# Latent attention's stages in another order, and stick-breaking's mask moved from TensorE to VectorE

## What was changed

TensorE's list now begins with the first queries (r, n), with the statistic of the queries (g) behind the first product; the keys (k) follow, then the scores of the first two heads, and only then the values (v) and the other queries. ScalarE and VectorE follow the same order: the root of the queries' statistic is taken in g, the latent keys and values are cut in c, the memory's halves are spread over four places (m), and the division d of heads 0 and 1 stands right behind their scores. The stream's slots follow. The memory has a buffer of its own, and its root is taken at the end of the stage. In stick-breaking the mask products are gone; VectorE scales all eight heads and adds the mask in the same operation.

```diff
-STREAM = [("in", 6), ("uk", 2), ("uv", 2), ("q", 5), ("wo", 8), ...
+STREAM = [("in", 6), ("qa", 3), ("uk", 2), ("uv", 2), ("qb", 2), ("wo", 8), ...
...
-MLA_PE = [("r", 0), ("n", 0), ("r", 1), ("n", 1), ("s", 0), ("n", 2), ("n", 3), ("s", 1), ("t", 0), ("t", 1), ("o", 0), ("o", 1),
+MLA_PE = [("r", 0), ("g", 0), ("n", 0), ("r", 1), ("n", 1), ("k", 0), ("k", 1), ("k", 2), ("k", 3), ("s", 0), ("v", 0), ("v", 1),
+          ("n", 2), ("n", 3), ("t", 0), ("t", 1), ("s", 1), ("o", 0), ("o", 1),
...
-MLA_ACT = [("r", 0), ("n", 0), ("r", 1), ("n", 1), ("e", 0), ("e", 1), ("n", 2), ("n", 3), ("t", 0), ("e", 2), ("t", 1), ("e", 3),
+MLA_ACT = [("r", 0), ("g", 0), ("c", 0), ("n", 0), ("r", 1), ("n", 1), ("m", 0), ("k", 0), ("k", 1), ("m", 1), ("k", 2), ("k", 3), ("m", 2), ("e", 0), ("e", 1),
+           ("v", 0), ("v", 1), ("m", 3), ("n", 2), ("n", 3), ("t", 0), ("t", 1), ("e", 2), ("e", 3),
...
-MLA_DVE = [("r", 0), ("n", 0), ("r", 1), ("n", 1), ("s", 0), ("n", 2), ("n", 3), ("d", 0), ("d", 1), ("s", 1), ("o", 0), ("o", 1),
+MLA_DVE = [("r", 0), ("g", 0), ("c", 0), ("n", 0), ("r", 1), ("n", 1), ("m", 0), ("k", 0), ("k", 1), ("m", 1), ("k", 2), ("k", 3), ("m", 2), ("s", 0), ("d", 0), ("d", 1),
+           ("v", 0), ("v", 1), ("m", 3), ("n", 2), ("n", 3), ("s", 1), ("o", 0), ("o", 1),
...
@@ TensorE, stick-breaking scores
-                    for bank, off in zip(banks, HALVES):
-                        mm(bank[:, first:first + queries.stop - queries.start], sbk[off, c, keys], sbq[off, c, queries], start=True, stop=False)
-                    for g, bank in enumerate(banks):
-                        last = mm(bank[:, first:first + P], C("ident"), C("notyet"), start=False, stop=True)
+                    for g, (bank, off) in enumerate(zip(banks, HALVES)):
+                        last = mm(bank[:, first:first + queries.stop - queries.start], sbk[off, c, keys], sbq[off, c, queries], start=True, stop=True)
...
@@ ScalarE, latent attention
-            act.wait_ge(sig("less_q_root"), 1)
...
+                elif kind == "g":
+                    act.wait_ge(sig("q_inverse"), 1)
+                    act_fn(of_tokens("q_root"), of_tokens("inverse", 4)[:, 2:4], ACT.Sqrt).then_inc(sig("q_roots"), 1)
+                elif kind == "k":
+                    if n % 2 == 0:
+                        cuts("uk", n // 2)
+                        act.wait_ge(sig("brow_stored"), 16)
+                        bank = wait_filled(act, ("mla", ("k", n)))
+                        drain(act_fn(kn[:, n, :], bank[:, :], ACT.Copy), ("mla", ("k", n)))
+                elif kind == "c":
+                    act.wait_ge(sig("ckv_ready"), 1)
+                    act_fn(ckvh[:, :, :], hraw, ACT.Copy).then_inc(sig("ckv_hi"), 1)
+                elif kind == "m":
+                    memory_high(n)
...
@@ ScalarE, stick-breaking: its sbz(0), sbz(2), sbz(4), sbz(6) go
-                act_fn(z8[:, h, 0:T], bank[:, 0:T], ACT.Copy, scale=hst[:, 0, 16 + h:17 + h])
-                drain(act_fn(z8[:, h, T:3 * P], bank[:, T:3 * P], ACT.Copy, scale=hst[:, 0, 24 + h:25 + h]), ("sbz", h))
...
@@ VectorE, stick-breaking
-                ts(z8[:, h, 0:T], bank[:, 0:T], hst[:, 0, 16 + h:17 + h], None, ALU.mult)
-                finish(ts(z8[:, h, T:3 * P], bank[:, T:3 * P], hst[:, 0, 24 + h:25 + h], None, ALU.mult), ("sbz", h))
+                stt(z8[:, h, 0:T], bank[:, 0:T], hst[:, 0, 16 + h:17 + h], C("notyet", T), ALU.mult, ALU.add)
+                finish(stt(z8[:, h, T:3 * P], bank[:, T:3 * P], hst[:, 0, 24 + h:25 + h], C("notyet"), ALU.mult, ALU.add), ("sbz", h))
...
-            sbz(3)
             fill_cut(19)
-            for h in (2, 3):
-                sb_abs(h)
-            for h in (5, 7):
-                sbz(h)
-            for h in range(4, 8):
-                sb_abs(h)
+            for c in range(1, 4):
+                for h in (2 * c, 2 * c + 1):
+                    sbz(h)
+                for h in (2 * c, 2 * c + 1):
+                    sb_abs(h)
```

More of the change, by code:

```diff
@@ L41 @@
 AHEAD = 3
-STREAM = [("in", 6), ("uk", 2), ("uv", 2), ("q", 5), ("wo", 8), ("memva", 2), ("mlp0", 2 * FC), ("memvb", 2),
+STREAM = [("in", 6), ("qa", 3), ("uk", 2), ("uv", 2), ("qb", 2), ("wo", 8), ("memva", 2), ("mlp0", 2 * FC), ("memvb", 2),
           ("swak", 2), ("swav", 2), ("swaqo", 16), ("memka", 1), ("mlp1", 2 * FC), ("memkb", 3), ("rwkv", 14), ("sbqk", 8),
@@ L65 @@
 CONSTS = [("ident", 128), ("ones", 1), ("causal", 384), ("cos", 256), ("sin", 256), ("blockones", 128), ("fromhere", 128),
-          ("before", 128), ("upto", 128), ("notyet", 128), ("before64", 64), ("ident64", 64), ("level", 6 * 64), ("level0t", 64)]
+          ("before", 128), ("upto", 128), ("notyet", 256), ("before64", 64), ("ident64", 64), ("level", 6 * 64), ("level0t", 64)]
 CCOL = {}
@@ L79, in constants @@
     c["fromhere"] = row >= col
-    c["notyet"] = np.where(row >= col, NEG, 0.0)
+    c["notyet"] = np.concatenate([np.where(row >= col, NEG, 0.0), np.zeros((P, P))], 1)
     future = np.where(col > row, NEG, 0.0)
@@ L179 @@
 MLA_TILE = {key: 6 * n for n, key in enumerate(k for k in MLA_PE if k[0] in "rn")}
+QUERY_SLOTS = [SLOT["qa"] + _n for _n in range(3)] + [SLOT["qb"] + _n for _n in range(2)]
 MLA_BEGUN = {key: [n for n in range(5) if tile <= 8 * n < tile + 6] for key, tile in MLA_TILE.items()}
@@ L210 @@
 _results("in", range(3, 6))
-_results("k", range(4))
-_results("qstat", [0])
 for _kind, _n in MLA_PE:
@@ L215 @@
         _results("mla", [("s", 2 * _n), ("s", 2 * _n + 1)])
-    elif _kind != "w":
+    elif _kind not in "vw":
         _results("mla", [(_kind, _n)])
@@ L335, in build @@
         with ExitStack() as first:
+            with ExitStack() as inner:
+                memraw = tensor(inner, "memraw", [P, 8, T])
             oh = tensor(first, "oh", [P, 8, T], F32R)
@@ L454, in memc @@
         def memc(c):
-            return qlat[:, c // 2, c % 2 * T:c % 2 * T + T]
+            return memraw[:, c, :]
         def hsq(j):
             return pT[:, j // 2, j % 2 * T:j % 2 * T + T]
-        memraw = qlat[:, 0:4, :]
         def score_buffer(stage, h):
@@ L837, in _ @@
                 chunk("in", j, ("in", j), xh, xl)
[L838 to L855, removed]
             def transposes(stage, h, blocks):
@@ L862, in transposes @@
                 close_result(last, (stage, ("t", h)))
-            for j in range(3, 6):
-                wait_drained(pe, ("in", j))
             for kind, n in MLA_PE:
@@ L871, in _ @@
                         for k in range(3):
+                            if n == 0:
+                                wait_drained(pe, ("in", 3 + k))
                             s, tile = divmod(MLA_TILE[(kind, n)] + 3 * e + k, 8)
                             if tile == 0:
-                                slot_start(SLOT["q"] + s)
-                            last = cut_product(bank[:, e * T:(e + 1) * T], SLOT["q"] + s, tile, cqh[:, k, :], cql[:, k, :], k == 0, k == 2, tile == 0)
+                                slot_start(QUERY_SLOTS[s])
+                            last = cut_product(bank[:, e * T:(e + 1) * T], QUERY_SLOTS[s], tile, cqh[:, k, :], cql[:, k, :], k == 0, k == 2, tile == 0)
                     close_result(last, key)
+                elif kind == "g":
+                    bank = open_result(key)
+                    pe.wait_ge(sig("in_sq"), 5)
+                    for t in range(2):
+                        for j in range(3):
+                            last = mm(bank[:, 32 * t:32 * t + 32], hsq(2 + j)[:, half(t)], C("ones", 1).broadcast_to([P, 32]), start=j == 0, stop=j == 2)
+                    close_result(last, key)
+                elif kind == "k":
+                    bank = open_result(key)
+                    pe.wait_ge(sig("ckv_cut"), 1)
+                    for e in range(2):
+                        for c in range(2):
+                            s, tile = divmod(2 * (2 * n + e) + c, 8)
+                            if tile == 0:
+                                slot_start(SLOT["uk"] + s)
+                            last = cut_product(bank[:, e * T:(e + 1) * T], SLOT["uk"] + s, tile, ckvh[:, c, :], ckvl[:, c, :], c == 0, c == 1, tile == 0)
+                    close_result(last, key)
+                elif kind == "v":
+                    gather("v", SLOT["uv"] + n, ckvh[:, n, :], ckvl[:, n, :], n == 0, n == 1)
                 elif kind == "s":
@@ L880, in _ @@
                     banks = [open_result(k) for k in keys]
-                    wait_drained(pe, ("k", n))
+                    wait_drained(pe, ("mla", ("k", n)))
                     wait_drained(pe, ("mla", ("n", n)))
@@ L1429, in _ @@
             act.dma_start(par[:, :], params_in).then_inc(sig("par_loaded"), 16)
-            act.dma_start(flat(memraw), memt).then_inc(sig("mem_loaded"), 16)
+            act.dma_start(memraw[:, :, :], memt).then_inc(sig("mem_loaded"), 16)
             act.dma_start(x[:, :, :], mem_tok).then_inc(sig("mem_tok_loaded"), 16)
@@ L1516, in _ @@
                 else:
```

(101 more changed lines are left out.)

## What the kernel has to compute

```python
def _mla(x, w_in, g_q, g_kv, w_uq, w_uk, w_uv, w_o, pos):
    h = x @ w_in
    c_q = _rmsnorm(h[..., :384], g_q)
    c_kv = _rmsnorm(h[..., 384:640], g_kv)
    k_r = _rope(h[..., 640:], pos)
    q = jnp.einsum('bsr,rhd->bshd', c_q, w_uq)      # 8 heads, 128 + 64
    q_n, q_r = q[..., :128], _rope(q[..., 128:], pos)
    # scores: q_n with c_kv @ w_uk, plus q_r with k_r; causal softmax
    # values: c_kv @ w_uv, then @ w_o
...
def stick_breaking_attention(q, k, v):              # 8 heads of 64
    z = jnp.einsum('bhqd,bhkd->bhqk', qb, kb).astype(jnp.float32) * scale
    mask = s_idx[None, :] < t_idx[:, None]
    log_1mb = jnp.where(mask, jax.nn.log_sigmoid(-z), 0.0)
    log_between = lax.cumsum(log_1mb, axis=3, reverse=True) - log_1mb
    attn = jnp.where(mask, jnp.exp(jax.nn.log_sigmoid(z) + log_between), 0.0)
...
def memory_branch(q, mem, mem_g, w_kv, q_g, k_g):
    kv = rms_norm(mem, mem_g) @ w_kv
```

## The kernel as it stood

| | before |
|---|---|
| median of 3 runs | 1152.22 us (1151.3 to 1153.06) |
| profiled execution: time, span | 1150.92 us, 1149.1 us |
| TensorE busy | 1105.9 us (96%) |
| VectorE busy | 756.0 us (66%) |
| ScalarE busy | 648.7 us (56%) |
| mean granted TensorE clock | 0.991 |
| chain that ended last | PE 84%, DVE 9%, ACT 5%, issue 2% |

### Profiler output for the unedited kernel

How to read it: one execution, slowest core, us unless ns; L and a number is a source line. 1 busy time by engine, 2 the same in 40 slices (tenths; PEclk the granted TensorE clock), 3 DMA queues, 4 the chain that set the end, 5 groups by cost and what they waited for, 6 DMA issues and landing times.

```text
span 1149.1 us, 22989 instructions
## 1 busy us (share of the span) xinstructions
PE 1105.9 (96%) x8627; PEld 999.4 (87%) x8627; DVE 756.0 (66%) x1300; ACT 648.7 (56%) x1156; POOL 10.0 (1%) x25
## 2 busy tenths in 40 slices
PE   6989999999999899999989899999989999999998
PEld 6868999999887699999989788898879988999997
DVE  5866755557866675555777744533674777877776
ACT  5856554445666655544468643534656447666564
POOL 1000000000000000000000000000000000000000
PEclk9999999999999999999999999999999999999999
DMA  8635556656554356665655331121215653666562
GB/s 339 216 100 202 185 185 188 190 185 193 173 183 129 93 183 184 185 190 186 192 160 165 112 108 60 64 68 56 74 56 167 197 186 114 217 183 185 180 194 99
DMA packets 49173, 181.75 MB, mean 158 GB/s; under 512 B 5536, under 2 KB 5696, under 8 KB 48208
## 3 DMA queue, kind: packets, MB, share of 16 engines
q1 hardware_dynamic: 46512, 168.32, 46.8%
q0 software_dynamic: 1584, 7.56, 2.1%
q10 hardware_dynamic: 1008, 4.89, 1.1%
HBM read 179.68 MB, written 1.07 MB: 157 GB/s over the span
## 4 chain that ended last, share of the span: by engine, by line
PE 84%; DVE 9%; ACT 5%; issue 2%; DMA 1%; DVEq 0%; POOL 0%; ACTq 0%; POOLq 0%
PE acc L700 27%; PE work L663 12%; PE work L667 12%; PE work L666 12%; PE acc L663 3%; PE acc L666 3%; PE acc L667 3%; DVE wlo L1963 2%; PE work L1153 2%; ACT whi L1386 2%; PE work L964 1%; PE work L780 1%; DVE res L1986 1%; PE work L861 1%; PE work L1131 1%
## 5 line engine op out<-in xcount | busy, mean ns | idle before, releaser
L1963 DVE TENSOR_TENSOR wlo<-raw,whi 128x1024 fp32r<-128x1024 f32 x319 | 389.1, 1222 | 179.9 <-ACT whi L1386 179.0
L1386 ACT ACTIVATE whi<-raw 128x1024 fp32r<-128x1024 f32 x319 | 335.6, 1056 | 123.2 <-PE acc L700 84.4
L663 PE MATMUL work<-xh,whi 128*128 128x256 f32 x1104 | 314.5, 285 | 5.1 <-DVE xl L1973 4.0
L666 PE MATMUL work<-xl,whi 128*128 128x256 f32 x1104 | 312.2, 283 | 0.0
L667 PE MATMUL work<-xh,wlo 128*128 128x256 f32 x1104 | 312.0, 283 | 0.0
L663 PEld LDWEIGHTS work<-xh,whi 128*128 128x128 f32 x1104 | 210.1, 190 | 15.4 <-issue 7.1
L666 PEld LDWEIGHTS work<-xl,whi 128*128 128x128 f32 x1104 | 209.7, 190 | 3.5
L667 PEld LDWEIGHTS work<-xh,wlo 128*128 128x128 f32 x1104 | 210.6, 191 | 0.0
L700 PE MATMUL acc<-whi,hl 128*128 128x512 f32 x344 | 108.0, 395 | 0.0
L700 PE MATMUL acc<-wlo,hh 128*128 128x512 f32 x344 | 108.0, 395 | 0.0
L700 PE MATMUL acc<-whi,hh 128*128 128x512 f32 x344 | 108.0, 395 | 0.0
(11 more groups left out here) (444 smaller groups left out, 1636.1 us busy)
## 6 DMA issues: line engine op xcount, KB each, us to landing
raw<-weights SPq DMA_DIRECT2D x319, 512.0 KB, 3.6
gb<-ln_rows POOLq DMA_DIRECT2D x4, 1024.0 KB, 7.5
qlat<-mem_t ACTq DMA_DIRECT2D x1, 1024.0 KB, 14.6
x<-mem_tok ACTq DMA_DIRECT2D x1, 1024.0 KB, 17.7
x<-x_tok ACTq DMA_DIRECT2D x1, 1024.0 KB, 6.8
qlat<-bias_scratch POOLq DMA_DIRECT2D x1, 1024.0 KB, 9.6
qlat<-bias_scratch POOLq DMA_DIRECT2D x4, 256.0 KB, 4.2
out_tok<-res SPq DMA_DIRECT2D x4, 256.0 KB, 2.1
```

Source lines behind the costliest of these rows:

```text
L663: a = mm(dst, whi[:, n % RING, col], hi, start=start, stop=False, skip_group_check=shared)
L666: mm(dst, whi[:, n % RING, col], lo, start=False, stop=False, skip_group_check=shared)
L1386: act_fn(whi[:, n % RING, :], raw[:, n % RING, :], ACT.Copy).then_inc(cut_hi, 1)
L1963: tt(wlo[:, n % RING, :], raw[:, n % RING, :], whi[:, n % RING, :].bitcast(F32), ALU.subtract).then_inc(cut_lo, 1)
```

## Measured

About level: a run takes 0.26% less time than it did.

| | before | with the change |
|---|---|---|
| median of 20 runs each | 1151.74 us | 1149.57 us (1146.66 to 1151.12) |
| ratio, 95% interval | | 0.9974 [0.9965, 0.9982] |
| profiled execution, span | 1149.1 us | 1148.0 us |
| TensorE busy | 1105.9 us | 1102.0 us |
| VectorE busy | 756.0 us | 759.2 us |

By the ratio the change is worth 0.26%, some 3.0 us (2.1 to 4.0 us by the interval; the two medians lie 2.2 us apart); 6.8 us had been forecast. The two places of the change went opposite ways.

What follows compares the result with a forecast made beforehand. TensorE was taken to bound the kernel where the change acts. From 1152.2 us, 3.5 us for attention and 3.3 us for stick-breaking were taken off, giving 1145.4 us, 8 in 10 between 1141.0 and 1150.0.

Steps and rivals of the forecast that it cites:

- the attention's term: First attention stage: about 6.5 us is not work, some 3 us of new waits expected; net gain 3.5 us.
- TensorE stands still twice in attention, and the new order fills both stops: First attention stage: stops of 1.1 us before the first key product and 2.7 us before the transposes, both filled.
- some 3 us of new waits among the keys and the first scores: Attention: key products 2 and 3 and first scores wait for banks from the second rotation's queue, some 3 us.
- values and two query products stand between the first scores and the first transposes, and that is a gain: Attention: some 10 us of products stand between first scores and first transposes, filling the 2.7 us stop.
- the slow clock behind the old stop: Attention, 67.3 to 70.3 us: value product pairs run slowly after the second stop, put at 1.7 us, an estimate.
- 1 us between the transposes and the first value product: First attention stage: some 1 us between transposes and first value product is not work.
- stick-breaking gains 3.3 us: Stick-breaking: mask products go, 4.5 us of TensorE, but the last banks come back a little later; 3.3 us kept.
- the mask products, forecast at 4.5 us: Stick-breaking: eight groups of four mask-product records, 0.64 us per group, together 4.5 us of TensorE without overlap at the edges.
- the wait for VectorE's banks: Stick-breaking: VectorE takes four more scaled copies, 0.48 us and a smaller part each, so last banks return a little later.
- The way to the other side: Longer in-order queues delay scores and rotations beyond the stops removed; stick-breaking only moves its wait to VectorE: 1155 us; slower 0.05.

## Review

### Why the prediction was right in one half and wrong in the other

**The main cause.** The change is 3.0 us faster because two effects of opposite sign meet. Stick-breaking without the mask products made the kernel 6.5 us faster when it was put in alone (ratio 0.9943 [0.9926, 0.996]). The new order of attention made it 3.1 us slower when it was put in alone (1.0031 [1.002, 1.0043]). The second came from TensorE standing 3.45 us ahead of the scores of heads 2 and 3, whose two PSUM banks still held query products 2 and 3. ScalarE was due to copy out the first of these and VectorE the second. In both queues a quarter of the memory's high and low halves stood ahead of the copy, with one weight cut on ScalarE and two on VectorE. With the copies put first the stop fell to 0.18 us, and the ratio from 0.9974 to 0.9945. With the memory's quarter alone moved behind the copies the stop was still 2.67 us.

**Forecast: 1145.4 us, 6.8 us faster.** The direction was right and 1149.57 us lies within the range of 1141.0 to 1150.0, but the gain was less than half of the forecast. The step that failed is the attention's term, given as 3.5 us gained and measured as 3.1 us lost. That the time lies in the range at all is in part luck: stick-breaking, forecast at 3.3 us, gained 6.5 us when put in alone and so made up for half of the attention's miss.

**Step: TensorE stands still twice in attention, and the new order fills both stops.** Right for the second stop: the transposes of heads 0 and 1 waited 2.7 us before and do not wait now. The first was only made shorter. The first key product no longer waits 1.1 us for its input, but the first query product now waits 0.7 us for the low part of the compressed queries, and the two waits end at nearly the same time (32.33 and 32.20 us).

**Step: some 3 us of new waits among the keys and the first scores.** About right: 0.7 and 0.2 us within the keys and 1.1 us ahead of the first scores, together 2.0 us, and with the 0.7 us within the first query product 2.7 us.

**Step: values and two query products stand between the first scores and the first transposes, and that is a gain.** Here it went wrong. These two products were counted as filling for TensorE and not followed to the engines that must copy them out. The second scores, behind the transposes, take just these two banks: the results go round four banks, and the transposes moved ahead of the scores. Before, the second scores took the banks of the first scores. The stop of 2.7 us ahead of the transposes became one of 3.45 us ahead of the second scores, so the waits of the stage summed to 6.1 us where before they were 4.0 us (without the first transfer's, 9.6 and 9.5 us).

**The clock.** Behind that stop the granted clock was 0.52, near 1.2 GHz, from 66.7 to 73.2 us. From the start of the second scores to the output projection it took 9.70 us (66.77 to 76.47); with the copies first and the put-off work spread out, at full clock, it took 7.36 us (63.24 to 70.60). The difference is 2.3 us, and as the 7.36 us hold a wait of 0.26 us that the 9.70 us do not, the slow clock cost some 2.6 us. The forecast had the slow clock behind the old stop as something to be saved, and did not reckon with a new one. It also set that saving too high, with 1.7 us for the slow clock and 1 us between the transposes and the first value product. From the start of the transposes to the value product it was 1.24 us (66.03 to 67.27), and the next six transposes took 0.66 us, so some 0.6 us there was not work. In a trace with the old order and no slow clock the output projection began only 0.7 us earlier (72.59 us in place of 73.31 us). The Trainium skill, Perfetto Trace Analysis, section Matmul Optimizations, says that the matmul engine scales its power with its use and should be kept to back-to-back batches; these two traces agree, with 0.52 behind the 3.45 us stop and 1.00 where that stop was 0.18 us, though a stop of 2.7 us left the clock at 1.00 in another trace (see the last section).

**Step: stick-breaking gains 3.3 us.** The mechanism was right and the size too small. From its first scores to the sums of the recurrence's outputs the stage went from 20.66 to 16.13 us, 4.5 us. The mis-sized term is that of the mask products, forecast at 4.5 us: without waits the scores of the four pairs took 8.9 us before and 3.5 us after, so 5.5 us went. Of these the wait for VectorE's banks that was foreseen took back 0.95 us, where 1.2 us had been kept for it. The rest of the 6.5 us that the part alone gained is not settled. Behind these sums the two traces differ by 1.5 us more, as the memory's spreading products took 3.56 us in the kernel before and 2.03 us with only stick-breaking changed; but they took 2.03 us too with the mask products still there and only the attention changed, so the mask products are not what slowed them.

**The way to the other side** was named rightly: longer in-order queues on ScalarE and VectorE that hold up TensorE by more than the old stops. It came true for the attention part alone, but stick-breaking did not follow it. The 1155 us named for it were for the whole change; that the attention alone took 1155.72 us is chance.

**What was left in the order.** With the copies first and the put-off work spread out, the output projection began at 70.60 us, against 73.31 us before and 76.47 us with the change, and the kernel took 0.993 [0.9909, 0.9951] of the time before. So by the traces the order itself can gain, and what stood ahead of the copies in the queues lost it. How much of the timed gain is the attention's is not settled: stick-breaking alone came to 0.9943 [0.9926, 0.996], and the intervals overlap. The traces give 2.7 us against the kernel before, and 2.0 us against the trace of stick-breaking alone, in which the old order ran at full clock and the output projection began at 72.59 us.

### What to carry to other kernels

When a product is moved forward to fill a wait, follow its result: who copies it out, what stands ahead of that copy in the engine's own queue, and which later product needs the bank. The Trainium skill, Perfetto Trace Analysis, section Optimizing Tensor Performance, asks that independent matmul groups go round different PSUM banks, so that copying out one overlaps the next; four banks went round here, and the 3.45 us stop came all the same, as two copies stood behind work that could wait. Copies that free a bank go first, and work that is needed only later goes behind them: the two cuts here were of weights for the output projection, which began some 10 us after VectorE was through with them. And it is worth spreading: put off in one lump such work stopped TensorE for 1.88 us ahead of the third scores, spread out for 0.26 us.

### What the hardware showed that was not expected

The same stop need not bring the lower clock. In the trace of the kernel before, the stretch behind the 2.7 us wait for the first transposes had a granted clock of 0.64. In the trace with only stick-breaking changed, the wait is the same and the clock full. The windows of the two, the kernel before first:

```profile
66.00:70.40 4.40, 4.00 (x14) 2.96 (x15) 2.27 (x13) 3.36 (x11) 0.00 (x0) 0.64 0.42 131
```

```profile
66.00:70.00 4.00, 2.83 (x16) 2.14 (x17) 2.22 (x13) 3.00 (x11) 0.00 (x0) 1.00 0.48 147
```

The output projection began at 73.31 us in the first and at 72.59 us in the second, 0.7 us earlier and not more, as a wait of 0.90 us between the outputs, 0.17 us in the first, took the rest back. Likewise the memory's spreading products in stick-breaking took 3.56 us at 0.52 in the kernel before and 2.03 us with only the attention changed, where the mask products were still ahead of them. So 0.7 to 1.5 us of a single trace can be a slow stretch that another execution does not have, and the forecast's 1.7 us for the old one rested on one such trace. The Trainium skill, TensorE: Matmul & The Clock Gate, Part 1, says that the clock's watch over activity runs freely and doesn't start anew with a kernel, so that the same kernel changes its clock at different places; these two pairs of traces, each of a stretch of the same code, are in line with it but do not prove it.

A masked copy costs VectorE no more than a scaled one: 0.48 us for 128x256 out of PSUM in either form, the second with a table of 128x256 added.
